# Eight 2 MB expert slots instead of six, and the bias band read in each layer

### Which function is being tuned?

```python
x = x + gate_m * rmsnorm(mixed, g_post_mix)            # first block, after attention and retention
h = rmsnorm(x, g_pre_ffn) * (1.0 + scale_f) + shift_f
affinity = softmax(h @ w_router)                       # 256 tokens, 16 experts
gates, idx = top_k(affinity.T, 32)                     # each expert takes 32 tokens
a = h[idx] @ w_gate; u = h[idx] @ w_up                 # 1024 -> 2048, per expert
ye = (silu(a) * u) @ w_down * gates                    # 2048 -> 1024
x = x + gate_f * rmsnorm(scatter_add(ye), g_post_ffn)
for i in range(2):                                     # second block, two layers
    x = x + 0.5 * swiglu_ffn(rmsnorm(x), ffn1_wi[i], ffn1_wo[i])
    ...                                                # mLSTM and sliding-window attention
    # logits + bias, with bias from rel_bias, the same in both layers
    x = x + mixed @ w_out[i]
    x = x + 0.5 * swiglu_ffn(rmsnorm(x), ffn2_wi[i], ffn2_wo[i])
    x = x + sigmoid(rmsnorm(x) @ w_ple_gate[i]) * (p[i] @ w_ple[i])
```

### Which lines change?

The expert ring has eight slots. The seventh is the whole of `wide`, the eighth is `hn` and `hT` together, which lie side by side. The first fill of each waits for what used the buffer before. The layers' first ring fills wait for the fills of slots 3 to 5, which are now those with numbers 187 to 189. As the experts overwrite `wide`, the bias band is read by SP in each layer, at the head of the constants of the layer, before the last step of the first feed-forward, and VectorE waits for that layer's band.

```diff
-BIG = 6
+BIG = 8
...
+        hn_at = nc.sbuf_base
         hn = sb("hn", [P, NT, D])
         hT = sb("hT", [P, KT, TOK])
+        turned_and_rows = nc.alloc_sbuf_tensor_at("turned_and_rows", [P, BIG_SLOT], F32, offset=hn_at)[:, :]
...
             if m < 3:
                 v = moe_ring[:, m, :]
+            elif m == 6:
+                v = wide.rearrange("p a n -> p (a n)")
+            elif m == 7:
+                v = turned_and_rows
             else:
...
                 if POS_LAYER <= pos < POS_LAYER + R:
-                    sp.wait_ge(S["big_used"], BIG + MOE_SLOTS - 2 + (pos - POS_LAYER) // 2)
+                    sp.wait_ge(S["big_used"], BIG + MOE_SLOTS - 4 + (pos - POS_LAYER) // 2)
...
-                if 3 <= i < BIG:
+                if 3 <= i < 6:
                     sp.wait_ge(S["slot_used"], POS_LAYER - R + 2 * (i - 3) + 2)
+                elif i == 6:
+                    sp.wait_ge(S["x_mid"], 1)
+                elif i == 7:
+                    sp.wait_ge(S["logits"], 1)
+                    sp.wait_ge(S["hn_split"], 1)
...
                 def layer_constants():
+                    sp.wait_ge(S["skew_written"], 16)
+                    sp.dma_start(band, bass.AP(skew.tensor, P, [[3 * P - 1, P], [3 * P * P, SW_H], [1, TOK]])).then_inc(
+                        S["band_full"], 16)
...
-            pool.wait_ge(S["skew_written"], 16)
-            nc.gpsimd.dma_start(band, bass.AP(skew.tensor, P, [[3 * P - 1, P], [3 * P * P, SW_H], [1, TOK]])).then_inc(
-                S["band_full"], 16)
...
-                        dve.wait_ge(S["band_full"], 16)
+                        dve.wait_ge(S["band_full"], 16 * (l + 1))
```

More of the change, by code:

```diff
@@ L229, in build @@
         x = sb("x", [P, NT, D])
+        hn_at = nc.sbuf_base
         hn = sb("hn", [P, NT, D])
+        assert nc.sbuf_base == hn_at + 4 * NT * D
         hT = sb("hT", [P, KT, TOK])
+        turned_and_rows = nc.alloc_sbuf_tensor_at("turned_and_rows", [P, BIG_SLOT], F32, offset=hn_at)[:, :]
         zeros = sb("zeros", [P, TOK])
```

### What does the profiler show before the change?

How to read it: one execution, slowest core, us unless ns; L and a number is a source line. 1 busy time by engine, 2 the same in 40 slices (tenths; PEclk the granted TensorE clock), 3 DMA queues, 4 the chain that set the end, 5 groups by cost and what they waited for, 6 DMA issues and landing times.

```text
span 2510.9 us, 33702 instructions
## 1 busy us (share of the span) xinstructions
PE 1969.8 (78%) x12491; PEld 1370.5 (55%) x12491; DVE 926.8 (37%) x1310; ACT 656.9 (26%) x921; POOL 40.4 (2%) x69
## 2 busy tenths in 40 slices
PE   7887765555565665556999987899989998789998
PEld 4554311111111111111899865799879987668996
DVE  1134000000000000000766655566656666466765
ACT  2011000000000000000544543444444444434443
POOL 0000000000000000000000000000000000000000
PEclk8897878877788778777999997899999999889999
DMA  9872799999999999999555531355535554234551
GB/s 345 314 285 85 325 428 427 428 428 427 428 426 428 428 428 427 427 428 402 175 188 197 178 109 61 132 185 182 186 104 199 175 187 151 84 113 140 200 192 59
DMA packets 172854, 659.78 MB, mean 263 GB/s; under 512 B 10003, under 2 KB 106044, under 8 KB 141764
## 3 DMA queue, kind: packets, MB, share of 16 engines
q1 hardware_dynamic: 169740, 652.03, 67.1%
q10 hardware_dynamic: 2376, 3.03, 0.5%
q0 software_dynamic: 624, 3.16, 0.3%
HBM read 655.55 MB, written 2.64 MB: 262 GB/s over the span
## 4 chain that ended last, share of the span: by engine, by line
issue 77%; PE 15%; DVE 3%; DMA 2%; ACT 1%; POOL 1%; POOLq 0%; SPq 0%; ACTq 0%; DVEq 0%; PEldq 0%; PEld 0%
PE PS L1709 11%; DMA ring<-in_w_ada 2%; PE PS L1460 1%; DVE units L198 1%; DVE arena L198 1%; PE PS L1420 1%; PE PS L1469 1%; POOL arena L571 0%; ACT arena L198 0%; DVE hn L198 0%; SPq L433 0%; DMA mod_rows<-wide 0%; ACT units L198 0%; PE PS L1501 0%; POOLq L598 0%
## 5 line engine op out<-in xcount | busy, mean ns | idle before, releaser
L1709 PE MATMUL PS<-hT_split,units 128*128 128x256 f32 x4416 | 553.7, 285 | 9.9 <-DVE hT_split L198 8.1
L1709 PEld LDWEIGHTS PS<-hT_split,units 128*128 128x128 f32 x4416 | 546.7, 193 | 20.3 <-DVE hT_split L198 11.1
L198 DVE TENSOR_TENSOR units<-ring,units 128x1024 fp32r<-128x1024 f32 (+2 forms) x384 | 466.4, 1215 | 236.8 <-ACT units L198 207.2
L198 ACT ACTIVATE units<-ring 128x1024 fp32r<-128x1024 f32 (+2 forms) x384 | 404.2, 1053 | 515.3 <-PE PS L1709 497.0
L198 DVE SCALAR_TENSOR_TENSOR arena<-arena,PS 128x512 f32<-128x512 f32 (+1 forms) x52 | 41.1, 791 | 823.5 <-ACT arena L198 511.9
L1671 PE MATMUL PS<-moe_ring,arena 128*32 128x512 f32 x1280 | 214.1, 808 | 152.9 <-DMA moe_ring<-in_w_gate_e 73.0
L1709 PE MATMUL PS<-units,hT_split 128*128 128x512 f32 (+2 forms) x1344 | 316.6, 397 | 18.1 <-DVE hT_split L198 18.0
L198 ACT ACTIVATE arena<-PS 32x256 f32<-32x256 f32 (+4 forms) x135 | 66.8, 495 | 977.4 <-PE PS L1679 324.8
L1709 PEld LDWEIGHTS PS<-units,hT_split 128*128 128x128 f32 x1344 | 258.8, 196 | 68.1 <-issue 11.0
L1709 PE MATMUL PS<-units,hid_split 128*128 128x512 f32 x1056 | 255.8, 392 | 0.0
L1671 PEld LDWEIGHTS PS<-moe_ring,arena 128*32 128x32 f32 x1280 | 41.7, 131 | 317.4 <-DMA moe_ring<-in_w_gate_e 114.4
(11 more groups left out here) (197 smaller groups left out, 1066.6 us busy)
## 6 DMA issues: line engine op xcount, KB each, us to landing
moe_ring<-in_w_gate_e SPq DMA_DIRECT2D x48, 2048.0 KB, 25.8
ring<-in_w_down_e SPq DMA_DIRECT2D x48, 2048.0 KB, 27.1
ring<-in_ffn_wi SPq DMA_DIRECT2D x88, 1024.0 KB, 5.4
ring<-in_w_up_e SPq DMA_DIRECT2D x32, 2048.0 KB, 26.1
moe_ring<-in_w_up_e SPq DMA_DIRECT2D x32, 2048.0 KB, 26.3
ring<-in_ffn_wo SPq DMA_DIRECT2D x44, 1024.0 KB, 4.9
ring<-in_w_in SPq DMA_DIRECT2D x40, 1024.0 KB, 5.4
ring<-in_w_gate_e SPq DMA_DIRECT2D x16, 2048.0 KB, 26.9
```

The lines of the kernel that those rows point to most:

```text
L198: return instruction(*args, **kwargs)
L1709: passes = [mm(out, lhs[i], rhs[j], start=start and i + j == 0, stop=stop and i == 1, **flags) for i, j in ((0, 0), (0, 1), (1, 0))]
```

### How fast was the old version?

| what | value |
|---|---|
| median of 3 runs (lowest to highest) | 2504.7 us (2504.56 to 2510.8) |
| the profiled execution's own time | 2512.7 us |
| its span | 2510.9 us |
| PE busy | 1969.8 us (78%) |
| VectorE (DVE) busy | 926.8 us (37%) |
| ScalarE (ACT) busy | 656.9 us (26%) |
| mean granted TensorE clock | 0.882 |
| moved by DMA | 659.78 MB, 263 GB/s over the span |

### What was predicted before the run?

The experts were taken as bound by transfers at 428 GB/s; two fills fewer behind the restart save 2 x 4.9 = 9.8 us, band read 0: 2504.7 - 9.8 = 2494.9 us, predicted as 2495 us, between 2490 and 2501 us.

### Faster or slower?

Change in run time: -0.45%.

| | kernel before | changed kernel |
|---|---|---|
| median of 20 runs each | 2509.01 us | 2497.84 us |
| lowest to highest | 2504.56 to 2518.91 us | 2490.87 to 2505.35 us |
| ratio, 95% interval | | 0.9955 (0.9946 to 0.9964) |
| profiled execution's own time | 2512.7 us | 2496.84 us |
| its span | 2510.9 us | 2495.0 us |

The change made the kernel 11.2 us faster by the medians, 9 to 13.5 us by the interval of the ratio.

What follows compares the result with a forecast made beforehand.

Steps and rivals of the forecast that it cites:

- the restart: In the experts, the next fill after PE uses up the first slot; claimed to stay at 264.94 us, with 9.8 us less behind it.
- The two fills land in time: Ahead of the experts, fills of slots 6 and 7 claimed to land by about 246 us, before PE needs them near 274 us.
- PE can't take it back: In the experts, PE claimed to wait for fills until the last one, so the 9.8 us gain stays.
- the layers add nothing: After the experts, first weights requested earlier; claimed worth nothing, since the split at 1194 us did not wait for them.
- The band read: 1 MB read moved from the idle stretch into the layers, done twice there; counted as 0 us, at most 2.
- The prediction's rival: In the layers, two band reads delay split weights 9.7 us each, ending at 2514 us; slower by over 0.3% given 0.03.

### Why was the prediction right, and where it was off?

**The stage is bound by its transfers, and its length is the bytes behind the restart.** The prediction said that the transfers stream at 428 GB/s from the moment PE has used the first slot (the restart), that this moment stays, and that two 2 MB fills fewer behind it are worth 4.9 us each. All three hold. The stream is at 428 GB/s before and after; the restart comes 3.3 us after the first expert multiplication starts before and 3.0 us with the change. The main cause of the measured gain is the two fills fetched while the transfers stood still: the experts take 925.5 us before and 915.9 us after, 9.6 us less, where 9.8 us were forecast. Over seven kernels, with one trace of each, the stage depends on the fills made ahead and on little else. The last column stops at the start of the last down multiplication, which waits for the last fill, and leaves out that multiplication's own 1.93 to 3.50 us:

| fills ahead | slots | what was run | experts, us | up to the last fill, us |
|---|---|---|---|---|
| 4 | 6 | kernel before, slots 4 and 5 filled late | 935.7 | 933.8 |
| 6 | 6 | kernel before | 925.5 | 923.5 |
| 6 | 6 | kernel before, band read in each layer | 926.4 | 923.0 |
| 6 | 8 | changed kernel, slots 6 and 7 filled late | 925.1 | 922.0 |
| 7 | 8 | changed kernel, slot 7 filled late | 920.8 | 917.7 |
| 8 | 8 | changed kernel | 915.9 | 912.5 |
| 8 | 8 | changed kernel, layers' weights as late as before | 915.8 | 912.3 |

From four to eight fills it is (935.7 - 915.9) / 4 = 4.95 us for each, or (933.8 - 912.5) / 4 = 5.3 us by the last column. The two ways of cutting the stage differ by up to 1.5 us, since the last multiplication ran at a granted clock between 0.54 and 1.00: before it took 1.93 us at 1.00, after the change 3.37 us at 0.56. So the close match of 9.6 to 9.8 us is in part luck. The last fill landed 11.0 us earlier in the stage, and 1.4 us of that went to the slower last multiplication. The page "DMA: Bandwidth & Descriptors" of the Trainium skill, section "Bandwidth", lists 425 GB/s for a 16 MB transfer from HBM by a core whose neighbour is idle, and puts the ceiling of the ports at 435.2 GB/s; the 428 GB/s of this stream agree.

**The two fills land in time.** The prediction had the seventh slot's fill issued right behind the sixth's and the eighth's with the router's logits, both landed well before PE needs them. They went out at 213.84 and 230.19 us and landed 15.9 and 7.2 us later, the last at 237.4 us; PE used them at 267.88 and 269.60 us without waiting. The page "DMA: Bandwidth & Descriptors" of the Trainium skill, section "Anatomy of one DMA — SWDGE (gpsimd) path", has a fit for one transfer issued from GpSimd: 2.0 us plus the bytes at 436 GB/s. An estimate by it is 6.8 us for 2.097 MB. The later of the two fills, issued by SP after the earlier one had landed, took 7.2 us, so the trace comes near it.

**PE can't take it back, and the layers add nothing.** The prediction said that PE waits for fills up to the last one and that the layers' earlier weight requests are worth nothing. The last down multiplication waited for its fill before (1.39 us) and after (2.26 us), so the end of the stage is still set by the last transfer. The layers' first weights were requested 20.7 us ahead of the end of the experts, at 1151.03 us, against 8.7 us before, at 1178.42 us. With that request alone put back to its old condition the kernel took 2496.36 us over 4 runs, level with the changed one.

**The band read.** The prediction counted nothing for it, at most 2 us, since PE is busy for 58.0 of 60 us around the first read and the transfers have room. In the changed kernel the two reads landed in 7.6 and 7.7 us in the layers, against 9.7 us beside the expert fills before. With the band read moved alone and six slots kept the kernel took 2508.53 us, ratio 0.9990 (0.9978 to 1.0003), and what follows the experts lasted 1323.2 us against 1323.7 us. The prediction's rival, that two reads of 9.7 us each are on the path and the time ends at 2514 us, is excluded. A gain of up to 5.5 us from the moved read is not excluded by that interval, but no part of the trace shows one above 0.5 us.

**What was off.** The starting point and the gain, in opposite directions. The prediction started from 2504.7 us, the median of three runs; over 20 runs it is 2509.01 us, 4.3 us more. The gain was forecast as 9.8 us and measured as 11.2 us. The two errors partly cancel, and that is luck: the forecast of 2495 us is only 2.8 us below the measured 2497.84 us. From 2509.01 us the same sum would have given 2499.2 us, still inside the stated range. The gain's interval, 9 to 13.5 us, holds the 9.8 us, so it isn't shown that anything is missing. There are hints: with eight slots and the two fills late the kernel took 2506.2 us, ratio 0.9983 (0.9968 to 0.9997), though its experts took as long as before. One part may be the depth itself, which the prediction counted as nothing. With 186 fills behind the restart, the landing of the last one came 920.3 and 920.2 us after it in the two six-slot kernels, and 919.0 us in the one with eight slots. That is 1.3 us in single traces. What makes up the rest was not settled.

**The profiled spans differ by more.** They are 15.9 us apart, 5.8 us of it ahead of the experts. Nothing that the change moves causes it: the prefetches into slots 4 and 5 go out at 218.35 us before and at 212.36 us after, 6.0 us apart already, and the two new fills come behind them. From there to the first expert multiplication it is 43.3 us before and 43.5 us after. In seven profiled executions that part took 255.9, 256.2, 257.3, 260.7, 261.1, 261.7 and 263.7 us, and the 256.2 us belong to a six-slot kernel that was slower as a whole. The four kernels with eight slots have the same instructions ahead of those prefetches, yet theirs go out at 212.4, 213.7, 217.4 and 220.5 us. So it is variation between executions, and reading the gain from the two spans would have credited it to the change.

### What carries over to other kernels?

In this stage, which streams at 428 GB/s from end to end, extra buffers were worth the bytes that they let in while the transfers would stand still, divided by that rate. Once the stream ran, two more slots gave about 1 us, in single traces. In a kernel with such a stage, look for the stretch where the DMA share is 0, ask which buffers are dead by then (norm weights, rows already transposed), and count bytes, not slots. To check such a gain, measure the stage between two instructions of the trace: 920.8 us with one fill early, between 925.1 us with none and 915.9 us with both, said more than the medians, whose runs spread over 10 us and more. Choose the two instructions with care: here the clock of one last multiplication moves the result by 1.5 us.

### What did the runs show of the hardware?

- The first block, nearly the same instructions in every kernel here, takes 255.9 to 263.7 us. The transfers from 50 to 100 us go along with it: 323 to 329 GB/s in the three traces with 255.9 to 257.3 us, 300 to 318 GB/s in the four with 260.7 to 263.7 us. The granted clock of that window is 0.93 in the first three and 0.80 to 0.86 in three of the others, but 0.93 also in the kernel before, which took 261.7 us. The clock alone doesn't sort them, and the cause is open. These two lines are of the changed kernel (255.9 us) and of the one with slot 7 filled late (263.7 us):

```profile
50.00:100.00 50.00, 41.59 (x188) 21.61 (x186) 5.54 (x7) 1.89 (x3) 0.77 (x1) 0.93 0.94 329
```

```profile
50.00:100.00 50.00, 36.60 (x153) 18.80 (x153) 1.22 (x1) 1.50 (x2) 0.00 (x0) 0.80 0.89 300
```

- A short serial piece can run at the lower clock. The eight multiplications that combine the last experts' rows took 3.70 us in the changed kernel, at a granted clock of 1.00 (2.4 GHz), and 6.67 us in the one with slot 7 filled late, at 0.50 (1.2 GHz) in their first 3.70 us and 0.55 over all. PE had come there by 32 multiplications of the last fill, at 0.60, behind a wait of 3.03 us. In the changed kernel it had come there by the same 32 at 0.56, behind a wait of 2.26 us, so what decides between the two isn't shown. The layers began 1.8 us later than in the changed kernel, counted from the last down multiplication's end. The line is of the kernel with slot 7 filled late:

```profile
1186.25 6.67 PE L1713 MATMUL PS<-arena 128*128 128x512 f32 x8 [1.80 <-ACT arena L198]
```
